# A chunked WKV recurrence in 1304 small products in place of 1730

**Profiler page.** One profiled execution on the slowest core, in us unless ns is written; L12 is line 12 of the kernel. 1 busy time (PEld: TensorE's weight loads), 2 busy tenths in 40 slices (PEclk: granted clock), 3 DMA queues, 4 the chain that ended last, 5 costly groups with the idle time before them and its releaser, 6 DMA issues.

```text
span 2169.5 us, 31726 instructions
## 1 busy us (share of the span) xinstructions
PE 1918.9 (88%) x12383; PEld 1402.2 (65%) x12383; DVE 1324.2 (61%) x2177; ACT 827.7 (38%) x1281; POOL 596.2 (27%) x612
## 2 busy tenths in 40 slices
PE   6999968877777777789999997799999999979999
PEld 4997844422222222238888887688888888858887
DVE  4777686667667666556447683465456555575454
ACT  2435432322222222215445563254444444564443
POOL 1000177777777777752000000030000000000000
PEclk9999989999999999999999999999999999979999
DMA  9982399999999999986553320146554555424553
GB/s 350 347 280 78 108 356 367 406 408 409 400 410 392 381 406 406 408 342 199 183 188 116 103 89 5 42 133 198 183 183 146 174 186 193 142 72 136 185 184 115
DMA packets 255571, 510.43 MB, mean 235 GB/s; under 512 B 14810, under 2 KB 173228, under 8 KB 252380
## 3 DMA queue, kind: packets, MB, share of 16 engines
q1 hardware_dynamic: 177898, 233.95, 32.7%
q0 software_dynamic: 74416, 270.83, 31.9%
q10 hardware_dynamic: 3138, 4.00, 0.6%
HBM read 507.68 MB, written 1.05 MB: 234 GB/s over the span
## 4 chain that ended last, share of the span: by engine, by line
PE 56%; POOL 18%; issue 8%; DVE 8%; DMA 7%; ACT 3%; SPq 0%; DVEq 0%; ACTq 0%
PE bank L639 22%; POOL big L1687 18%; PE bank L667 11%; PE bank L409 10%; DMA big<-in_peer_v,aux 5%; PE bank L2300 3%; PE bank L1595 2%; PE bank L369 1%; DMA big<-in_w_mod 1%; DVE w_lo L319 1%; PE bank L682 1%; DMA big<-in_peer_u,aux 1%; ACT w_hi L315 1%; DVE big L1778 1%; DVE aux L1043 0%
## 5 line engine op out<-in xcount | busy, mean ns | idle before, releaser
L1595 PE MATMUL bank<-big 128*128 128x512 f32 x1008 | 503.9, 625 | 152.2 <-DMA big<-in_peer_v,aux 150.0
L319 DVE TENSOR_TENSOR w_lo<-w_raw,w_hi 128x2048 fp32r<-128x2048 f32 x198 | 453.5, 2292 | 269.3 <-ACT w_hi L315 269.0
L1595 PEld LDWEIGHTS bank<-big 128*128 128x128 f32 x1008 | 173.8, 191 | 461.4 <-DMA big<-in_peer_v,aux 332.7
L315 ACT ACTIVATE w_hi<-w_raw 128x2048 fp32r<-128x2048 f32 x198 | 378.3, 1911 | 228.5 <-PE bank L639 109.7
L1778 DVE SCALAR_TENSOR_TENSOR big<-big,aux 128x1024 f32<-128x1024 f32 x256 | 313.4, 1224 | 218.7 <-DMA big<-in_peer_u,aux 218.2
L1687 POOL DMA_INDIRECT big<-in_peer_u,aux x256 | 268.3, 1048 | 105.9 <-issue 76.4
L1687 POOL DMA_INDIRECT big<-in_peer_v,aux x256 | 259.8, 1015 | 88.3 <-issue 64.4
L639 PE MATMUL bank<-w_hi,hh 128*128 128x512 f32 x704 | 278.7, 396 | 2.8 <-DVE x L1466 1.7
L639 PE MATMUL bank<-w_lo,hh 128*128 128x512 f32 x704 | 274.3, 390 | 0.0
L1672 ACT ACTIVATE big<-ident,aux 128x128 f32<-128x128 f32 x252 | 100.5, 400 | 440.5 <-PE bank L1595 352.6
L639 PE MATMUL bank<-w_hi,hl 128*128 128x512 f32 x704 | 265.5, 390 | 0.0
(11 more groups left out here) (422 smaller groups left out, 2748.9 us busy)
## 6 DMA issues: line engine op xcount, KB each, us to landing
w_raw<-in_ffn_w_in SPq DMA_DIRECT2D x176, 512.0 KB, 4.6
w_raw<-in_ffn_w_out SPq DMA_DIRECT2D x44, 1024.0 KB, 4.9
big<-in_w_mod SPq DMA_DIRECT2D x24, 1024.0 KB, 7.9
w_raw<-in_w_in SPq DMA_DIRECT2D x22, 1024.0 KB, 9.5
w_raw<-in_rwkv_w_rkv SPq DMA_DIRECT2D x12, 1024.0 KB, 5.1
w_raw<-in_peer_w_query SPq DMA_DIRECT2D x8, 1024.0 KB, 5.5
w_raw<-in_w_kv SPq DMA_DIRECT2D x8, 1024.0 KB, 5.4
w_raw<-in_w_out SPq DMA_DIRECT2D x4, 1024.0 KB, 5.1
```

What stands on the lines that cost most here:

```text
L315: act.activation(w_hi[i][:, :], w_raw[i][:, :], ACT.Copy).then_inc(S("w_hi"), 1)
L319: dve.tensor_tensor(w_lo[i][:, :], w_raw[i][:, :], w_hi[i][:, :].bitcast(F32), ALU.subtract)\
L1595: mm = pe.matmul(bank[4 + 2 * tt + half][:, :], diag[:, turn % RROWS, :], ring_rows[turn % RROWS][:, half * 512:(half + 1) * 512], start=( ...
```

**Old kernel.**

| What | Number |
|---|---|
| share of the span: TensorE matmul, weight load, VectorE, ScalarE, GpSimd | 88%, 65%, 61%, 38%, 27% |
| the recurrence, from the span's start | about 1297 to 1402.6 us |
| granted clock of TensorE in it | 1.00 |
| matmul records of the product line (L2300) | 3456 |
| share of the chain of work that ended last: L2300 | 3.4% |
| the same: issue, in the whole kernel | 8.4% |

**Task.**

```python
def step(S, inp):                       # S: (head, v_dim, k_dim)
    r_t, w_t, k_t, v_t, a_t, b_t = inp
    sa = jnp.einsum('bhij,bhj->bhi', S, a_t)
    S = S * w_t[:, :, None, :] + sa[..., None] * b_t[:, :, None, :] + v_t[..., None] * k_t[:, :, None, :]
    return S, jnp.einsum('bhij,bhj->bhi', S, r_t)
...
y = wkv7_scan(heads(r), heads(decay), heads(k), heads(v), -kk, kk * a_h)
mean = jnp.mean(y, axis=-1, keepdims=True)
var = jnp.mean(jnp.square(y - mean), axis=-1, keepdims=True)
y = ((y - mean) * lax.rsqrt(var + RWKV_LN_EPS)).reshape(B, T, C) * ln_g + ln_b
```

**Change tried.** Keys (beta and kappa) and queries (alpha and rho) are written side by side, chunk by chunk, so that a single step P multiplies both keys with both queries with 128 moving columns; for the lower head of a pair, both keys are also one stationary of 128 columns, for the upper one they are two of 64. The steps K, RB, RK and one of the two products of D go into P. KV gives both the right side x and the part of y that comes from the values, with 128-column weights, and X adds both parts that come from the state. The square of N1 (N2) goes: N1 is applied three times, in w1, w2 and w3. TD makes T1 and the transpose of D4 together, with 128 moving columns. Values are multiplied with the identity less 1/64 when they are turned, so the mean of y is zero and the four `y_centre` go. A chunk has six ticks, with one kind of product after another, not interleaved. GpSimd forms T in two halves. VectorE writes the pairs in four operations as before; eight small copies of masks are added much earlier. The waits between steps are written anew.

```diff
+        centre = aux[:, 6144:6144 + DH]
...
+        queries = aux[:, 0:2 * SLOTW].rearrange("p (k c w n) -> p k c w n", c=CHUNKS, w=2, n=CHUNK)
+        keys = big[:, 6 * SLOTW:8 * SLOTW].rearrange("p (k c w n) -> p k c w n", c=CHUNKS, w=2, n=CHUNK)
+        tok_bk = aux[:, 4096:5120].rearrange("p (h n) -> p h n", h=2)
+        solved = aux[:, 5120:6144].rearrange("p (m n) -> p m n", m=2)
+        mix_tiles = [[big[:, b * SLOTW + h * 1024:b * SLOTW + (h + 1) * 1024] for h in range(2)] for b in (1, 3)]
...
-        WKV_TERMS = {"D": (("be", "al"), ("al", "be")), "K": (("ka", "al"),), "RB": (("be", "rh"),), "RK": (("ka", "rh"),),
-                     "D2": (("Dt", "D"), ("D", "Dt")), "D4": (("D2t", "D2"), ("D2", "D2t")), "D8": (("D4t", "D4"),),
-                     "T1": (("D2", "T"),), "T2": (("D4", "T"),), "T3": (("D8", "T"),), "N": (("T", "E"), ("E", "T")),
-                     "N2": (("N", "N1"),), "be": (("be", "I"),), "ka": (("ka", "I"),), "x": (("K", "v"), ("al", "S")),
-                     "u": (("T", "x"),), "u1": (("N1", "u"),), "u2": (("N2", "u"),),
-                     "S": (("be_tok", "u"), ("ka_tok", "v"), ("I", "S")), "y": (("RK", "v"), ("rh", "S"), ("RB", "u"))}
...
-            return [([("N2", c), ("be", c + 1), ("K", c + 1)], [("D", c + 1)]),
-                    ([("D2", c + 1)], [("x", c)]),
-                    ([("D4", c + 1)], [("u", c)]),
-                    ([("T1", c + 1), ("u1", c), ("D8", c + 1)], []),
-                    ([("T2", c + 1), ("u2", c), ("ka", c + 1)], []),
-                    ([("T3", c + 1), ("S", c)], [("y", c)]),
-                    ([("RB", c + 1), ("RK", c + 1)], [("N", c + 1)])][i]
...
+            return [[("S", c - 1), ("D", c + 1), ("y", c - 1)],
+                    [("X", c), ("P", c + 1)],
+                    [("u", c), ("N1", c), ("D2", c + 1)],
+                    [("D4", c + 1), ("TD", c + 1), ("w1", c)],
+                    [("w2", c), ("T2", c + 1), ("D8", c + 1), ("B", c)],
+                    [("w3", c), ("T3", c + 1), ("V", c), ("KV", c + 1)]][i]
...
-                        mm = pe.matmul(bank[c][ch, k * DH:(k + 1) * DH], vT[ch, k, c * CHUNK:(c + 1) * CHUNK],
-                                       ident[ch, ch], start=True, stop=True)
+                        mm = pe.matmul(bank[c][HALF[1 - g], k * DH:(k + 1) * DH], vT[ch, k, c * CHUNK:(c + 1) * CHUNK],
+                                       centre[ch, :], start=True, stop=True)
...
-            pe.wait_ge(S("wkv_act"), wkv_count(WKV_ACT, "y", CHUNKS - 1, 1))
+            pe.wait_ge(S("wkv_dve"), wkv_count(WKV_DVE, "y", CHUNKS - 1, 1))
             keep_warm(pe, 14)
...
+            def own(h, j):
+                return HALF[h], slice(j * DH, (j + 1) * DH)
+
+            def pair_of(inputs, h, j):
+                return inputs[HALF[h], 4 * g + j, c].rearrange("p w n -> p (w n)")
+
+            def stationaries(inputs, h, j):
+
+                if h == 0:
+                    return [(pair_of(inputs, 0, j), slice(0, P))]
+                return [(inputs[HALF[1], 4 * g + j, c, 0], HALF[1]), (inputs[HALF[1], 4 * g + j, c, 1], HALF[0])]
...
+            if name == "P":
+                for j in range(4):
+                    for h in range(2):
+                        for keys_of, to in stationaries(keys, h, j):
+                            mm = pe.matmul(wkv_pair(h, g)[to, j], keys_of, pair_of(queries, h, j), **alone)
...
+            elif name == "TD":
+                for j in range(4):
+                    for h in range(2):
+                        r, col = own(h, j)
+                        both = powers[r, c % 2:4:3 - c % 2, g * T + j * DH:g * T + (j + 1) * DH]
+                        mm = pe.matmul(wkv_sides(0, g)[r, :, j], m["D2"][r, col], both, **alone)
+            elif name == "KV":
+                for j in range(4):
+                    for h in range(2):
+                        mm = pe.matmul(bank[4 * g + 2 + h][:, j * DH:(j + 1) * DH],
+                                       wkv_mix(c, g, h)[HALF[1 - h], j].rearrange("p w n -> p (w n)"), values(h, j),
...
+                lhs, rhs = {"D4": ("D2t", "D2"), "D8": ("D4t", "D4"), "T2": ("D4", "T"), "T3": ("D8", "T"), "N1": ("E", "T"),
+                            "u": ("T", "x"), "w1": ("N1", "u"), "w2": ("N1", "W"), "w3": ("N1", "W")}[name]
+                for j in range(4):
+                    for h in range(2):
+                        r, col = own(h, j)
+                        mm = pe.matmul(wkv_slot(name, g)[r, col], m[lhs][r, col], m[rhs][r, col], **alone)
...
-                    m = wkv_matrices(c, g)
-                    pool.wait_ge(S("wkv_dt"), 2 * c + g + 1)
-                    pool.tensor_tensor(m["T"].rearrange("p (j n) -> p j n", j=4), m["Dt"].rearrange("p (j n) -> p j n", j=4),
-                                       ident64.unsqueeze(1).to_broadcast([P, 4, DH]), ALU.add).then_inc(S("wkv_t"), 1)
+                    pool.wait_ge(S("wkv_dve"), wkv_count(WKV_DVE, "P", c, g))
+                    for h in range(2):
+                        r = HALF[h]
+                        p = pool.tensor_tensor(wkv_matrices(c, g)["T"][r, :].rearrange("p (j n) -> p j n", j=4),
+                                               wkv_mix(c, g, h)[r, :, h], ident64[r, :].unsqueeze(1).to_broadcast([DH, 4, DH]),
+                                               ALU.add)
+                    p.then_inc(S("wkv_t"), 1)
...
-        def y_centre(dve, c):
-
-            o = dve_order[0]
-            dve.wait_ge(S("wkv_act"), wkv_count(WKV_ACT, "y", c, 1))
-            o(dve.tensor_reduce(y_columns(y_stat, c), y_chunk(y_tok, c), AXX, ALU.add))
-            o.wait()
-            o(dve.tensor_scalar(y_columns(y_mean, c), y_columns(y_stat, c), 1.0 / DH, None, ALU.mult))
-            o.wait()
-            dve.tensor_tensor(y_chunk(y_tok, c), y_chunk(y_tok, c),
-                              y_columns(y_mean, c).unsqueeze(2).to_broadcast([P, KT, DH]), ALU.subtract)\
-               .then_inc(S("y_centred"), 1)
...
+                elif name == "P":
+                    for h in range(2):
+                        product = wkv_pair(h, g) if h == 0 else wkv_pair(h, g)[:, :, ::-1, :]
+                        v = dve.tensor_tensor(wkv_mix(c, g, h), product,
+                                              mix_masks[h].unsqueeze(1).to_broadcast([P, 4, 2, DH]), ALU.mult)
...
+            dve.tensor_scalar(centre, ident64, 1.0 / DH, None, ALU.subtract)
...
-            dve.tensor_tensor(keyT, keyT, growth, ALU.mult).then_inc(S("wkv_in"), 1)
...
+            dve.tensor_tensor(queries[:, :, :, 1], by_chunk(rT), by_chunk(hf[:, :, :]), ALU.mult).then_inc(S("wkv_in"), 1)
...
+            dve.tensor_tensor(keys[:, :, :, 0], by_chunk(aT), by_chunk(growth), ALU.mult).then_inc(S("wkv_in"), 1)
```

More of the change, by code:

```diff
@@ L1827, in fold_masks @@
                     o(dve.tensor_copy(wkv_masks[half, 0, DH:P], ident[half, half]))
+                for at, first, second in ((1, 2, 3), (2, 4, 4), (3, 4, 4), (4, 3, 2)):
+                    for half, mask in ((slice(0, DH), first), (slice(DH, P), second)):
+                        o(dve.tensor_copy(wkv_masks[half, at, DH:P], wkv_masks[half, mask, 0:DH]))
                 o.wait()
@@ L1917, in wkv_matrices @@
         def wkv_matrices(c, g):
[L1919 to L1924, removed]
@@ L1927, in build_program @@
-        HALF = [slice(0, DH), slice(DH, P)]
-        SWAPPED = ("D", "Dt", "D2", "D2t", "D4", "D4t", "D8", "T", "E", "x")
-        WKV_TERMS = {"D": (("be", "al"), ("al", "be")), "K": (("ka", "al"),), "RB": (("be", "rh"),), "RK": (("ka", "rh"),),
[5 rows of a table removed]
[L1937 to L1942, removed]
-        def wkv_tick(c, i):
-            return [([("N2", c), ("be", c + 1), ("K", c + 1)], [("D", c + 1)]),
-                    ([("D2", c + 1)], [("x", c)]),
-                    ([("D4", c + 1)], [("u", c)]),
-                    ([("T1", c + 1), ("u1", c), ("D8", c + 1)], []),
-                    ([("T2", c + 1), ("u2", c), ("ka", c + 1)], []),
-                    ([("T3", c + 1), ("S", c)], [("y", c)]),
-                    ([("RB", c + 1), ("RK", c + 1)], [("N", c + 1)])][i]
+            return dict(T=group(powers[:, c % 2], g), D2=group(powers[:, 2], g), D2t=group(powers[:, 3], g),
+                        D8=group(powers[:, 2], g), D4t=group(powers[:, 3], g),
+                        D=group(low[:, 0], g), D4=group(low[:, 0], g), E=group(low[:, 1 + c % 2], g), N1=group(low[:, 3], g),
+                        u=group(solved[:, 0], g), W=group(solved[:, 1], g), x=group(mixed_x, g), S=group(state, g))
@@ new lines, in wkv_mix, with wkv_tok @@
+        def wkv_mix(c, g, h):
+            return mix_tiles[c % 2][h][:, g * 512:(g + 1) * 512].rearrange("p (j w n) -> p j w n", j=4, w=2)
+        def wkv_tok(g, h):
+            return group(tok_bk[:, h], g)
+        HALF = [slice(0, DH), slice(DH, P)]
+        mix_masks = [wkv_masks[:, 1:3, DH:P], wkv_masks[:, 3:5, DH:P]]
+        low_masks = wkv_masks[:, 0:2, 0:DH]
```

(254 more changed lines are left out.)

158 lines of the change are left out of this document (10 added, 148 removed).

**After the run.** Run time went up by 2.4%.

The change makes the kernel slower: 2231.72 us (2218.08 to 2245.67) against 2178.0 us (2167.39 to 2191.39), a ratio of 1.0238 with a 95% interval of 1.0201 to 1.0276. The profiled execution took 2223.15 us, with a span of 2221.4 us.

The account below looks back on a forecast made before the run. The prediction took TensorE's instruction supply to bound the recurrence: 78 us for 2608 matmuls, close to 74 of streaming, plus about 10 for the end chunks, gave 88, 17 less. Kernel 2164 us, between 2148 and 2176.

Parts of the forecast that it names:

- the rate of square tiles in two quadrants: Recurrence: 26.4 ns a matmul, taken from the earlier kernel's stretch of 245 in 6.48 us.
- its count of 23 units: Recurrence: some 23 units of eight products, 0.42 us each, for a group and chunk, over 8 groups and chunks.
- its 88: Recurrence: the whole stage was to take 88 us, 17 less than before.
- about 74 us of streaming: Recurrence: TensorE's estimated time streaming the products, less what the last chunk leaves out.
- about 10 at both ends: First and last chunk: chains of six or seven steps, each ending in some 0.42 us and semaphores, add about 10 us.
- the rate of supply: Recurrence: instruction supply allows about 30 ns a matmul with its load; 2608 matmuls take 78 us.
- The doubling for 128 moving columns: P and TD in the recurrence: streaming 128 columns doubles their time.
- The named danger: Recurrence: waits set the pace, 30 ticks of 4.3 us, stage 129 us, kernel about 2204; slower by over 1%: 0.05.
- Dropping the centring: After y: gives nothing, since the 6.31 us of clock-keeping products follow y all the same.
- The paired writes: Writes of keys and queries: pairing them should be neutral.

**Why the prediction was wrong.**

**What set the time.** The change's three steps P (keys with queries), X (queries with the state) and B (the keys turned) put a 64x128 tile for the lower head beside two 64x64 tiles for the upper head, pair after pair. TensorE does not overlap tiles of these two shapes as it does tiles of one. That is the main cause: with square tiles only in these three steps, and everything else of the change kept, the recurrence took 91.9 us in place of 156.9 and the kernel 2163.05 us, a ratio to the kernel before of 0.9933; with wide tiles only, the recurrence took 97.2 us. Either shape alone is fast, the two by turns are slow. Putting all wide tiles of a step ahead of the square ones, the same instructions, gave 118.6 us: 38 us went with the number of turns. What is left there over the square tiles, 27 us, is for the most part the rows at full clock: X and B take some 1.1 us more than square tiles in each of 12 groups, and P 1.2 in each of 8, which makes 23 us. The matmuls' starts in the trace show two things in it. Four wide tiles in a row stand on the same half of the rows, and their matmuls start every 112 ns, where with wide tiles only they alternate between the halves and start two every 105 ns; and two turns a group remain, with 202 ns from the last wide start to the first square one. The Trainium skill, "TensorEngine Tiling (Array Packing)", Key Properties, says that a change of the tiling mode, not merely of the tile, drains TensorE. By that rule each pair would drain it twice; the runs agree in direction, and X at 2.49 us by turns against at most 1.04 all wide and about 0.5 all square is the price here.

**The clock.** The granted clock falls six times in the stage, four times while P runs, once just behind B and once in X, though the records have TensorE busy throughout: 0.62 in the first P, 1296.0 to 1305.8 us, and 0.77 over the stage, which is some 72 us at the lower level, 1.2 GHz (twice 0.23 of 156.9). X takes 2.49 us at full clock and 4.08 at half. The fall within the stage follows the mixed tiles and goes with them: 1.00 with square tiles only. It is a multiplier of the cost and not its origin, since X and B take 2.44 us even where P is square and the clock is 0.97 in the mean. No run separates the clock's own part of the 65 us between the change and the square tiles, but the trace allows an estimate. At full clock the pairs of P start 0.78 us apart, so P would take 3.12 us a group; eight of these and twelve times 2.49 for X and B are 55 us, against some 13 with square tiles. About 42 of the 65 us would then be there at full clock too, and some 23 go with the clock.

**The step that failed.** The forecast was 2164 us, with a range of 2148 to 2176. It priced every step at the rate of square tiles in two quadrants, 26.4 ns a matmul, and doubled it for 128 moving columns. Eight products to a step, as its count of 23 units needs, that is 0.84 us for P in a group and 0.42 for X and B; the three steps hold twelve products in a group. Measured were 4.2 to 5.1 us for P, mostly at half clock, and 2.44 to 2.49 for X and B at full clock. In all the three steps were priced at some 12 us and took 71: 59 of the 69 us by which the stage missed its 88. The shape of the stationary had been read in the change and was left out of the price; no row of the kernel before has a wide tile beside square ones, since all its products in the stage are 64x64, so there was no row to price it from, and the range should have shown that.

**The rest of the sum.** The forecast was 88 us for the stage, from about 74 us of streaming and about 10 at both ends. These two make 84; the 88 is the 10 and the 78 that 2608 matmuls take at the rate of supply. With square tiles only in the three steps the stage took 91.9 us, with 80 products more than the 1304 counted. That this is near 88 is in part luck: TensorE was busy for 86.8 of it, so the streaming was priced too low (sixteen square matmuls in two quadrants took 0.46 us, not 0.42) and the ends too high. The doubling for 128 moving columns was right in kind: with square tiles P takes 0.87 us, beside 0.42 to 0.6 for X.

**The limit of supply.** The kernel before was read as held to 30 ns a matmul by the supply of instructions, from gaps after every 122 matmuls. The traces bear this out further than the prediction did. From one gap's end to the next, TensorE's matmuls, weight loads and semaphore instructions number 255 to 257 in the kernel before (from 1313 to 1389 us), or 511 to 512 where one gap is missing. With no wide tile at all, KV's products made square too, gaps came back in other steps: from 1329 to 1383 us seven stand 255 to 257 instructions after the one before, and two more 767 and 1025, about three and four times 256. There 2896 matmuls took 91.1 us, 31.5 ns each. KV's time was halved, some 4 us less on TensorE, but the stage was only 0.7 us shorter than with KV wide, while the gaps grew by some 4 us. The limit did not bind in the change itself, which has no such gap. So the gaps go by the count of instructions; what makes them was not changed by any run and stays open.

**The way it could have been slower.** The named danger, with a chance of 0.05, was that the waits would set the pace, with T in two halves on GpSimd, and the kernel would come to 2204 us. It did come out slower, but not for that: TensorE was busy for 155.88 of 156.91 us, and no wait of it for GpSimd stands in the stage.

**Centring and writing.** Dropping the centring was to give nothing, because the clock-keeping products follow y all the same. The end agrees: from the last y to the output projection it takes 14.0 us both before (1402.54 to 1416.54) and after (1452.88 to 1466.89), with the 6.31 us of clock-keeping products in it. No run put the centring back alone. The paired writes were neutral too, 2.20 to 2.30 us each, against 2.20 to 2.28 unpaired.

**What to carry to other kernels.**

Count products last and shapes first: on small tiles, a step should hold one shape of stationary, and wide tiles should alternate between the halves of the rows; saving 80 products by mixing shapes cost 65 us here. Price a shape only from a row that has it beside the same neighbours, and widen the range where there is none. Where a stage at full clock is full of "issue", fewer instructions help only as long as those left run no slower than they arrive.

**What the runs showed of the hardware.**

- Tiles of two shapes by turns: X, 8 wide and 16 square matmuls, takes 2.49 us at full clock, 104 ns a matmul; 16 wide ones alone take 0.84 to 1.04 us, 32 square ones about 0.5.
- Tiles of one shape on the two halves of the rows start 6 to 7 ns apart; a wide tile and a square one on the other half start 148 to 202 ns apart, in X at full clock. Wide tiles on one half start every 112 ns.
- A TensorE that is recorded busy all the time can still lose its clock: 9.77 of 9.77 us busy in the first P, and 0.62 granted.
- The gaps in the kernel before come after 255 to 257 of TensorE's instructions (matmuls, loads, semaphores), or twice that, from 1313 to 1389 us; the matmuls of the product line waited 23.2 us for "issue" in 21 gaps. The Trainium skill, "Runtime: NRT & Kernel Launch", Instruction fetch mechanics, says that instructions are refilled in blocks of 256 and that crossing a block is mostly hidden. The size agrees; if the gaps are these crossings, hidden they are not in the kernel before. The profile's instruction queue does not contradict it: 31726 instructions and 82 packets before, 30013 and 75 after, so 1713 instructions less for 7 packets less, 245 each; the other runs give 254 to 284 in the same way, since packets come whole.
